# Last steps of an expert layer, and the three seams around it, divided by token half; GpSimd makes two low parts

**Profile.** The page is one execution under the profiler, slowest core; times in us unless marked ns, Lnnn a source line. Parts: engine busy times, 40 slices in busy tenths (PEclk is TensorE's granted clock), DMA queues, the critical chain, the costliest instruction groups (busy, mean ns, idle before and its releaser), DMA issues.

```text
span 3041.9 us, 32615 instructions
## 1 busy us (share of the span) xinstructions
PE 2676.2 (88%) x12294; PEld 1923.2 (63%) x12294; DVE 1725.7 (57%) x2213; ACT 886.3 (29%) x962; POOL 550.3 (18%) x532
## 2 busy tenths in 40 slices
PE   8999999787777777777777879999999999999998
PEld 8999878632223222222222338998788888888886
DVE  5556557835555555555565464544656555655445
ACT  5333431111011111111111014534434444444443
POOL 0000003544444333333343320000000000000000
PEclk9999999999999999999999989999999999999999
DMA  7554578999999999999999985544455555555553
GB/s 252 174 167 159 174 235 338 391 407 421 422 421 422 422 422 422 422 422 422 422 422 421 409 326 166 167 143 162 138 194 161 186 192 191 184 190 192 193 191 141
DMA packets 222153, 859.95 MB, mean 283 GB/s; under 512 B 17648, under 2 KB 24176, under 8 KB 149232
## 3 DMA queue, kind: packets, MB, share of 16 engines
q0 software_dynamic: 73728, 536.90, 42.7%
q1 hardware_dynamic: 148336, 321.80, 31.6%
HBM read 856.56 MB, written 2.10 MB: 282 GB/s over the span
## 4 chain that ended last, share of the span: by engine, by line
PE 60%; DMA 30%; DVE 5%; issue 3%; ACT 1%; POOL 1%; POOLq 0%; DVEq 0%; ACTq 0%
DMA vb<-in_peer_v,vidx 28%; PE PS L542 11%; PE PS L2240 8%; PE PS L2407 8%; PE PS L544 6%; PE PS L571 4%; PE PS L575 4%; PE PS L573 4%; PE PS L589 4%; PE PS L591 4%; PE PS L593 4%; DMA ub<-in_peer_u,uidx 2%; DVE ub L1652 1%; DVE wl L458 1%; ACT wh L453 1%
## 5 line engine op out<-in xcount | busy, mean ns | idle before, releaser
L2240 PE MATMUL PS<-vb,diag 128*128 128x512 f32 x1920 | 887.1, 607 | 282.5 <-DMA vb<-in_peer_v,vidx 282.4
L458 DVE TENSOR_TENSOR wl<-raw,wh 128x2048 fp32r<-128x2048 f32 x274 | 628.2, 2293 | 683.8 <-ACT wh L453 683.3
L2240 PEld LDWEIGHTS PS<-vb,diag 128*128 128x128 f32 x1920 | 349.2, 191 | 820.2 <-issue 442.8
L1652 DVE CUSTOM_DVE_ANT_0 ub<-ub,RES 128x2048 f32<-128x2048 f32 x256 | 586.7, 2293 | 490.1 <-DMA ub<-in_peer_u,uidx 489.1
L453 ACT CAST wh<-raw 128x2048 fp32r<-128x2048 f32 x274 | 522.5, 1907 | 806.6 <-PE PS L544 261.8
L542 PE MATMUL PS<-XHL,wh 128*128 128x512 f32 x1408 | 488.2, 391 | 0.0
L544 PE MATMUL PS<-XHL,wl 128*128 128x256 f32 x1408 | 394.2, 280 | 0.0
L810 POOL DMA_INDIRECT ub<-in_peer_u,uidx x256 | 280.3, 1095 | 601.2 <-DVE uidx L1636 479.7
L810 POOL DMA_INDIRECT vb<-in_peer_v,vidx x240 | 250.3, 1043 | 618.6 <-PE PS L2240 592.3
L1087 ACT ACTIVATE diag<-ident,ew 128x128 f32<-128x128 f32 x246 | 94.3, 399 | 848.4 <-PE PS L2240 844.2
L571 PE MATMUL PS<-XHL,wh 128*128 128x256 f32 x1152 | 329.5, 286 | 4.8 <-DVE XHL L1350 3.2
(11 more groups left out here) (357 smaller groups left out, 2195.3 us busy)
## 6 DMA issues: line engine op xcount, KB each, us to landing
raw<-in_w_in SPq DMA_DIRECT2D x112, 1024.0 KB, 5.1
raw<-in_w_ffn_gate SPq DMA_DIRECT2D x44, 1024.0 KB, 5.2
raw<-in_w_ffn_up SPq DMA_DIRECT2D x44, 1024.0 KB, 5.1
raw<-in_w_ffn_down SPq DMA_DIRECT2D x44, 1024.0 KB, 4.8
raw<-in_w_out SPq DMA_DIRECT2D x32, 1024.0 KB, 5.0
raw<-in_peer_wq SPq DMA_DIRECT2D x10, 1024.0 KB, 6.2
wq_early<-in_peer_wq SPq DMA_DIRECT2D x6, 1024.0 KB, 9.0
ub<-in_peer_u,uidx POOLq DMA_INDIRECT x256, 16.4
```

Of the source, the lines that this page charges most:

```text
L458: dve.tensor_tensor(wl[u % 2][:], raw[u][:], wh[u % 2][:].bitcast(F32), ALU.subtract).then_inc(lo_full[u % 2], 1)
L1652: dve.tensor_tensor_reduce(ub[k % RING][:], ub[k % RING][:], RES[:, tb, :], 1.0, 0.0, ALU.mult, ALU.add, dots[:, tb, k:k + 1]).then_inc(S. ...
L2240: m = pe.matmul(PS[:, 4 * tb + b, :], diag[:, k, :], vb[k % RING][:, b * W:(b + 1) * W], start=False, stop=False, skip_group_check=True)
```

**Old kernel.**

| what | value |
|---|---|
| median of three runs | 3044.12 us |
| profiled execution, its own time | 3043.81 us |
| its span | 3041.9 us |
| TensorE matmul busy | 2676.2 us (88%) |
| VectorE busy | 1725.7 us (57%) |
| ScalarE busy | 886.3 us (29%) |
| GpSimd busy | 550.3 us (18%) |
| gathers (software DMA queue) | 536.90 MB, 42.7% of 16 engines' span |

**Computes.**

```python
# block 1: mixer, then the expert layer (8 heads x 16 experts of 16384, per token)
h = layernorm(ALPHA * h + mix @ w_out)
q = (h @ wq); s = q . keys; 16 best pairs per head -> eid, gate = softmax(top)
act = gelu(sum_d u[eid] * h)               # u rows: 2048 floats per token and expert
ff  = sum over heads, experts (gate * act) * v[eid]
h = layernorm(ALPHA * h + ff)
# block 2
x = h; h = rmsnorm(x)
proj = h @ w_in_2                          # 14 slabs of 512 columns; the first read is i_a ("value slab")
x = x + mixers(proj) @ w_out_2
h = rmsnorm(x)
x = x + (silu(conv(h @ w_gate)) * (h @ w_up)) @ w_down
return rmsnorm(x)
```

**Patch.**

1. Division of the last step: DVE_ROWS has 9 rows instead of 10, PE_ROWS 7 instead of 6; LAG is 8 instead of 12; GpSimd issues the last rows later among the v rows of the step before.
2. Value slab: all four units have buffers of their own (units 2 and 3, called 3 and 4 in the change's title, in the u buffers); ScalarE makes their high parts between the two norms, GpSimd their low parts; TensorE does half 0 of all four units before it turns half 1.
3. Three seams. Last slab of each output projection: all units held, half 0's product is complete before half 1's, and the norm is done by halves. For the third norm the first two FFN units are also done by halves. In the last slab of the down projection half 0 is done over all units first, and the last norm and its stores are done by halves and quarters.
4. The first v rows are gathered before the wait for the third step's indices; two score products and one Gelu stand in another order.

```diff
-DVE_ROWS = (0, 1, 2, 3, 8, 10, 12, 13, 14, 15)
+DVE_ROWS = (0, 1, 2, 5, 9, 12, 13, 14, 15)
-LAG = 12
+LAG = 8
+    def value_hi(u):
+        return (wh[0], wh[1], ubr[0], ubr[2])[u]
+    def value_lo(u):
+        return (wl[0], wl[1], ubr[1], ubr[3])[u]
+    def value_high(act, u):
+        act.wait_ge(raw_full[u], (S_IN2 + 1) * 16)
+        act.copy(value_hi(u)[:], raw[u][:]).then_inc(hi_full[u % 2], 1)
+    def value_low(pool, u):
+        pool.wait_ge(hi_full[u % 2], S_IN2 * 2 + 2)
+        pool.tensor_tensor(value_lo(u)[:], raw[u][:], value_hi(u)[:].bitcast(F32),
+                           ALU.subtract).then_inc(lo_full[u % 2], 1)
...
# gpsimd
+        for k in range(RING):
+            v_row(0, 0, k, True)
         wait_alone(pool, S.uidx_ready, 3, S.pool_passed)
...
-        for j, k in enumerate(range(TOPK - LAG, TOPK)):
+        for k, rows in ((8, ()), (9, ()), (10, (0,)), (11, (1,)), (12, ()), (13, ()), (14, (2,)), (15, range(3, TOPK))):
             v_row(LAST - 1, 0, k, False)
-            if j % 2:
-                last_row(j // 2)
-        for k in range(LAG // 2, TOPK):
-            last_row(k)
+            for j in rows:
+                last_row(j)
+        pool.wait_ge(*last_used(9))
+        pool.wait_ge(S.acc_done, 4)
+        for u in (2, 3):
+            value_low(pool, u)
...
# scalar
-        for tb in range(TB):
-            root(6 + 2 * tb, rstd[:, tb:tb + 1])
-            z_squares(tb)
-            root(7 + 2 * tb, rstd[:, tb:tb + 1])
-            x_hi(act, 1, 4 * tb, 4 * tb + 4)
+        root(6, rstd[:, 0:1])
+        z_squares(0)
+        root(7, rstd[:, 0:1])
+        x_hi(act, 1, 0, 4)
+        act.wait_ge(*last_used(10))
+        value_high(act, 2)
+        root(8, rstd[:, 1:2])
+        value_high(act, 3)
+        z_squares(1)
+        root(9, rstd[:, 1:2])
+        x_hi(act, 1, 4, 8)
...
# vector
-        for k in range(4):
+        for k in (0, 1, 2):
             last_row(k)
         dve.wait_ge(S.v_done, LAST * TOPK)
...
         second_norms(0)
-        last_row(8)
+        last_row(5)
         x_lo(dve, 1, 0, 4)
-        last_row(10)
-        last_row(12)
+        for k in (9, 12, 13, 14):
+            last_row(k)
...
         dve.wait_ge(S.ffsum, 4)
-        last_row(13)
-        last_row(14)
         dve.wait_ge(*last_sem(15))
...
+        def third_norm(tb):
+            dve.wait_ge(S.out_half, 3 + tb)
...
+            for q in range(4):
+                y = slice(q * W, q * W + W)
+                dve.scalar_tensor_tensor(NRM[:, tb, y], RES[:, tb, y], r1, GAIN[:, y], ALU.mult,
+                                         ALU.mult).then_inc(S.nrm_part, 1)
+        third_norm(0)
+        split_lo(dve, S_FF, 0)
+        split_lo(dve, S_FF, 1)
+        x_lo(dve, 2, 0, 4)
+        third_norm(1)
+        x_lo(dve, 2, 4, 8)
...
+        last_adds(0)
+        last_root(0)
+        for q in range(4):
+            last_scale(0, q)
+        last_adds(1)
...
+        last_root(1)
+        for q in (2, 3):
+            last_scale(1, q)
...
# tensor
+        def value_tokens(u, tb):
+            y = slice(tb * P, tb * P + P)
+            for c in range(UC):
+                d = u * UC + c
+                for x, w in ((XH, value_hi), (XH, value_lo), (XL, value_hi)):
+                    m = pe.matmul(tm_out(0)[:, tb, :], x[:, d, y], w(u)[:, c, :], start=d == 0 and x is XH and w is value_hi,
+                                  stop=d == DC - 1 and x is XL, skip_group_check=True)
+            return m
         pe.wait_ge(S.xt_lo, 12)
-        for u in range(2):
-            pe.wait_ge(lo_full[u], 2 * S_IN2 + 1)
-            mm_tokens(pe, u, 0, 0)
+        for u in range(UNITS):
+            pe.wait_ge(lo_full[u % 2], 2 * S_IN2 + u // 2 + 1)
+            value_tokens(u, 0)
         turn_quarters(1)
-        for u in range(2):
+        for u in range(UNITS):
             pe.wait_ge(S.xt_lo, 13 + u)
-            mm_tokens(pe, u, 0, 1).then_inc(w_free[u], 1)
-        for u in range(2, UNITS):
-            pe.wait_ge(lo_full[u % 2], 2 * S_IN2 + 2)
-            pe.wait_ge(S.xt_lo, 13 + u)
-            mm_unit(pe, u, 0, False).then_inc(w_free[u % 2], 1)
+            m = value_tokens(u, 1)
+            if u in (0, 3):
+                m.then_inc(w_free[u % 2], 2)
...
+        def wide_tokens(u, tb):      # 64 products for units 0 and 1, each of the low ones 128 columns wide
+            y = slice(tb * P, tb * P + P)
+            for t in range(4):
...
+                for c in range(UC):
+                    x = slice(t * P, t * P + P)
+                    d = u * UC + c
+                    pe.matmul(o[:, :, y], wh[u][:, c, x], XHL[:, d, :, y], start=d == 0 and tb == 0, stop=False,
+                              skip_group_check=True)
+                    m = pe.matmul(low_out(0)[:, t, y], wl[u][:, c, x], XH[:, d, y], start=False, stop=False,
+                                  skip_group_check=True)
```

More of the change, by code:

```diff
@@ L237, in build @@
         final = sem("final")
+        final_act = sem("final_act")
+        last_scale = sem("last_scale")
     base = (nc.sbuf_base + 63) // 64 * 64
@@ L486, in lead, with run_slabs @@
         split(eng, s0, 1)
[L488 removed]
+    def run_slabs(eng, split, s0, n, events, ahead=False, done=2):
         for i in range(2, 4 * n + 2):
[L493 removed]
+            if done <= i < 4 * n + ahead:
                 split(eng, s0 + i // 4, i % 4)
@@ L527, in low_out, with pe_wide_slab, wide_unit @@
         return PS[:, 4 * buf:4 * buf + 4, T:2 * T]
-    def pe_wide_slab(pe, half, buf, x_in=None):
+    def pe_wide_slab(pe, half, buf):
         pe.wait_ge(evac[buf], half)
-        o, low = wide_out(buf), low_out(buf)
[L533 to L546, removed]
+        for u in range(UNITS):
+            pe.wait_ge(lo_full[u % 2], half * 4 + buf * 2 + u // 2 + 1)
+            wide_unit(pe, u, buf).then_inc(w_free[u % 2], 1)
+    def wide_unit(pe, u, buf):
+        k = u % 2
+        o, low = wide_out(buf), low_out(buf)
+        for t in range(4):
+            for c in range(UC):
+                x = slice(t * P, t * P + P)
+                d = u * UC + c
+                pe.matmul(o[:, t, :], wh[k][:, c, x], XHL[:, d, :, :].rearrange("p a n -> p (a n)"),
+                          start=d == 0, stop=False, skip_group_check=True)
+                m = pe.matmul(low[:, t, :], wl[k][:, c, x], XH[:, d, :], start=False,
+                              stop=d == DC - 1, skip_group_check=True)
+        return m
     def pe_slab(pe, half, buf, cm, events=None, slab=None, x_in=None):
@@ L603, in bank4 @@
         return PS[:, b, :].rearrange("p (c n) -> p c n", n=P)
-    def turn_x(pe, n, src):
-        for tb in range(TB):
[L609 to L614, removed]
     def x_wide(d):
@@ L625, in h_bank, with x_bank @@
         return bank4((g + 4) % 8)
+    def x_bank(n, g):
+        return bank4(g if n == 1 else 4 + g % 4)
     def x_hi(act, n, g0=0, g1=8):
@@ L776, in _ @@
                 load_unit(sp, i + S_DOWN, u, wdn[ds(i * UNITS + u, 1)].rearrange("o p b n -> (o p) b n"))
-        sp.wait_ge(S.tm_ready, 4)
+        sp.wait_ge(S.nrm_part, 16)
         sp.dma_start(GAIN[:], row(inp["final_norm_gain_2"], D)).then_inc(S.norm_in, 16)
[L779 to L782, removed]
+        rows = out[0].rearrange("(b p) d -> b p d", p=P)
+        sp.wait_ge(S.final, 4)
+        sp.dma_start(rows[0], RES[:, 0, :]).then_inc(S.stored, 16)
+        for q, ready, value in ((2, S.final, 5), (0, S.final_act, 1), (3, S.final, 6), (1, S.final_act, 2)):
+            sp.wait_ge(ready, value)
+            sp.dma_start(rows[1][:, q * W:(q + 1) * W], RES[:, 1, q * W:(q + 1) * W]).then_inc(S.stored, 16)
+        sp.wait_ge(S.stored, 16 * 5)
     @block.gpsimd
@@ L854, in _ @@
             u_row(1, 1, k, False)
+        for k in range(RING):
+            v_row(0, 0, k, True)
         wait_alone(pool, S.uidx_ready, 3, S.pool_passed)
[L856 to L859, removed]
+        u_row(2, 0, 0, False)
+        between = {5: 1, 6: 2, 8: 3, 9: 4, 11: 5, 12: 6, 14: 7}
+        for k in range(RING, TOPK):
             v_row(0, 0, k, True)
-            for j in between.get(k, ()):
-                u_row(2, 0, j, False)
+            if k in between:
+                u_row(2, 0, between[k], False)
         for k in range(LAG, TOPK):
@@ L998, in bound_exp @@
             act.activation(lb1[:], lb1[:], ACT.Exp).then_inc(S.lb_exp, 1)
-        run_slabs(act, split_hi, S_OUT, 3, plan([(1, 2, bound_exp), (2, 2, keys_turned)]), 2)
-        split_hi_held(act, S_OUT + 3, 2)
-        split_hi_held(act, S_OUT + 3, 3)
+        run_slabs(act, split_hi, S_OUT, 3, plan([(1, 2, bound_exp), (2, 2, keys_turned)]), 1)
+        for u in range(1, UNITS):
+            split_hi_held(act, S_OUT + 3, u)
         root(4, rstd[:, 0:1])
@@ L1076, in _ @@
         scores_out(9)
+        act.wait_ge(S.dots_ready, 2)
+        act.activation(acts[:, 1, :], dots[:, 1, :], ACT.Gelu).then_inc(S.gelu_ready, 1)
         def weigh(n, tb, gelu=True, rows=range(TOPK)):
@@ L1222, in _ @@
```

(189 more changed lines are left out.)

32 lines of the change are left out of this document (13 added, 19 removed).

**After the run.** The kernel needs nearly the same time, 0.41% less.

The changed kernel took 3030.54 us (median of five runs, 3028.84 to 3032.85) beside 3043.49 us for the kernel before (3041.02 to 3044.79): ratio 0.9959, 95% interval 0.9946 to 0.9973. It is faster by 13 us, half of what was forecast and just above the range. A second set of eight runs of the unchanged changed kernel gave 3030.02 us and the ratio 0.9958 (0.9946 to 0.9971). The profiled execution took 3030.54 us with a span of 3028.5 us.

A forecast was written before the change was run, and what follows sets the result against it. Expert-layer gathers at 422 GB/s were taken to set the pace, leaving gains at the entry and where TensorE runs dry. Exit 12 + third norm 3 + end 9 + entry 1.5 = 25.5 us, so 3019 us, range 3006 to 3030 us.

The forecast's parts named there:

- What bounds the kernel: Expert layer: the gathers set the pace at 422 GB/s, DMA share 1.01; the middle stays, gains lie at entry and three seams.
- the step named as the way to a slower kernel: Expert layer: LAG 8 makes each of 16 steps wait some 2 us; with slow narrow products and GpSimd blocking VectorE, 3055 us.
- Exit of the expert layer: Around half 1's norm, where TensorE waits 19.2 us: overlapped work and an earlier norm, less GpSimd's cost, gain 12 us.
- 4.5 us of split waits saved: Exit of the expert layer: some 4.5 us of TensorE's waiting for high and low parts go.
- The hold-up: Exit of the expert layer: GpSimd's two low parts, 4 to 5 us each, may hold up VectorE's passes: minus 5 us.
- The 7 us from the nearer v rows and the new division: Exit: LAG 8 brings half 0's last v rows three 2.5 us gathers nearer, VectorE has one row less; norm 7 us earlier.
- 5.5 us of work move into the wait: Exit of the expert layer: 24 products of half 0 at 0.227 us each run during TensorE's wait for half 1's norm.
- Third norm: Before the FFN: 6.7 us wait overlapped and 2 us of transposes, less 32 more narrower low products: net 3 us.
- The fear: First two FFN units by halves: in the slower case, the narrow low products run at a quarter of the rate.
- The end: After TensorE's last product at 3025.92: 16.0 us to the span's end shrink to about 7 us by halves and quarters, gain 9 us.
- Entry: Entry of the expert layer, where the page shows 391 and 407 GB/s: gain 1 to 2 us.

**Where the prediction held and where it failed.**

**What bounds the kernel: right.** The forecast said that the gathers of the expert layer run at 422 GB/s before and after and that gains lie only at its entry, its exit, the third norm and the end. In the traces 320 MB in the middle of that layer (from 128 to 448 of 512 MB, 2^20 bytes each) take 795.5 us before and 795.4 us after. So the step named as the way to a slower kernel, that a shorter lag makes every step wait for its v row, did not happen. All leads arose at the seams.

**Main cause of the measured outcome.** The changed kernel took 3030.5 us, forecast were 3019 us. Each seam's overlap works, and together the seams gain 22.7 us of the forecast 25.5 us: 3.6 at the first output projection, 2.8 at the entry, 5.4 at the exit, 6.2 at the third norm, 4.7 at the end. Then 9.3 us are given back in the FFN, for which the forecast had no term and which the change does not touch in form: its pairs of a high (512 columns) and a low product (256 columns) take 353.3 ns instead of 346.7 ns, 1376 times (the slow and the fast rhythm below). That leaves 13.4 us between the two spans. A kernel that differs only by a pause on TensorE at the start of the FFN ran its pairs at 346.7 ns in its profile and took 3026.2 us, although the pause itself costs 6 us.

**Exit of the expert layer: forecast 12 us, measured 5.4 us.** The forecast was 5.5 us of products moved into the wait, 4.5 us of split waits saved, half 1's norm 7 us earlier, and 5 us lost to VectorE being held up by GpSimd. Against the traces and runs:
- The hold-up was named with the right mechanism and too small: VectorE's passes grew by 7.9 us in the trace, at two GpSimd passes of 4.8 us. With these two passes cut to 16 columns, the kernel took 3022.3 us instead of 3030.5 us and the centring passes fell from 6.98 to 2.74 us. That run also took away most of TensorE's 14.0 us of waiting for the low parts, so the 8.2 us are not the hold-up alone. The Trainium skill ("SBUF — State Buffer", section "SBUF: two separate sides") says that a VectorE instruction with two SBUF inputs and a GpSimd instruction that reads SBUF take one port pair in turn, each for its whole length. The trace agrees: the quarter of 0.7 us that began behind GpSimd's start took 4.4 us and ended 0.5 us behind GpSimd's pass.
- The 7 us from the nearer v rows and the new division were too many. From the last packet of the gathers to the first turn of half 1 (its transposes on TensorE) it was 19.9 us before. With the low parts on VectorE, so with no hold-up, it was 16.8 us, which is 3.1 us better. The rest of the earlier finish came from gathers that ended earlier. In the changed kernel it was 24.1 us.
- The step in words, "5.5 us of work move into the wait", held in part. The 24 products ran at half clock between waits for the low parts and took 10.6 us, and the last of them ended at 1821.1 us, just as half 1 was turned (1821.16 us): TensorE itself was ready no sooner than VectorE. With the low parts on VectorE and those products behind the wait again the kernel took 3029.5 us beside 3030.0 us. Moving them to GpSimd bought nothing net.

**Third norm: forecast 3 us, measured 6.2 us.** The forecast was 6.7 us of waiting and 2 us of transposes saved, less the cost of the first two FFN units by halves. It counted 32 more low products; there are 32 more high ones of half the width too. The fear was narrow low products at a poor rate. In the trace of the changed kernel (timeline of TensorE at the start of the FFN):

```profile
2275.16 0.34 PE L2473 MATMUL PS<-XHL,wh 128*128 128x256 f32 x1
...
2275.33 0.22 PE L2475 MATMUL PS<-XHL,wl 128*128 128x128 f32 x1
2275.39 0.34 PE L2473 MATMUL PS<-XHL,wh 128*128 128x256 f32 x1
...
2275.56 0.22 PE L2475 MATMUL PS<-XHL,wl 128*128 128x128 f32 x1
2275.62 0.34 PE L2473 MATMUL PS<-XHL,wh 128*128 128x256 f32 x1
```

A pair of half width starts every 0.23 us against 0.35 us for a full one. Two units by halves are 64 x 0.23 = 14.7 us instead of 32 x 0.35 = 11.2 us, 3.5 us more. The same overlap removed the 6.7 us wait and ran the transposes of both halves at full clock, some 1.9 us for 16. Before, they stood behind the wait at half clock (chain):

```profile
2293.49 6.12 PE PS L612 x32
```

So 6.7 + 2.3 - 3.5 = 5.5 of the 6.2 us are accounted for. The forecast had the wait and the transposes about right; the mis-sized term is the cost of the halves, 5.7 us in its sum (6.7 + 2 - 3) and 3.5 us in the trace.

**Nothing was forecast for the FFN, and it cost 9.3 us.** This is the step that made the total wrong: the forecast summed the seams and had no term for the pace of the stages between them. The one profile before the change was in the fast rhythm throughout its FFN, so no row of it hinted at a second one. What the runs tell:
- Where TensorE goes into the FFN without a pause (the changed kernel, 13 runs in 3028.2 to 3032.9 us; the same with 16 columns on GpSimd, 4 runs in 3021.8 to 3023.7 us; the same with low parts on VectorE, 6 of 7 runs in 3029.4 to 3031.6 us) the times lie in one band, and all four profiles show 353.3 ns.
- Where TensorE pauses there (both halves awaited; a pause before the third unit; that pause with 16 columns on GpSimd) 13 runs fall into two bands about 9 us apart, nine of them in the lower one (one of these, 3024.3 us, lies between). Three of these runs were profiled: one is fast (346.7 ns), two are slow (353.3 ns). The kernel before, which waits there for its whole norm, has both bands as well: beside the experiments 11 of its 22 runs took over 3047 us (median 3049.8) and 11 under 3045 us (median 3040.6), and its profile (3043.8 us) is at 346.7 ns. All five runs that the change was first measured against lie under 3045 us; against the upper band the changed kernel would be 19 us faster instead of 13 us.
- In the profile with the pause alone the clock was at half for 5 us behind the pause; in the kernel before, PEclk was 0.66 in the window from 2290 to 2300 us. In the changed kernel it stayed at 1.00 through the FFN's start. The two slow profiles with a pause have a spell at half clock as well, so neither the pause nor the spell decides it alone.

So entering the FFN without a pause goes with the slow rhythm in nearly every run, and a pause goes with the fast one in about two runs of three. Why the rhythm differs is open. That the changed kernel's seam sets it is supported by the pause experiments and not fully shown: only profiled runs show their rhythm, the other runs are put into a band by their time. The products themselves are the same in both programs, with the same operands, order and waits in the loop.

**The end: forecast 9 us, measured 4.7 us.** The forecast took 3025.92 us as the end of TensorE's last product and 16.0 us from there to the end. That moment is the start of half 0's adds; the last product ends at 3028.6 us, so the tail was 13.3 us. The chain line gives when the adds began, not when TensorE stopped. After, the tail is 3028.5 - 3019.9 = 8.6 us instead of the estimated 7: from 3023.66 us on the stores of the last quarters take the rest, 4.8 us. So the tail before was taken 2.7 us too long and the tail after 1.6 us too short, 4.3 us of gain together.

**Entry: forecast 1 to 2 us, measured 6.4 us.** The last slab of the first output projection ends 3.6 us earlier, and the v rows gathered ahead seem to fill the gathers' gaps: DMA moved 374 GB/s from 640 to 660 us before and 420 GB/s after. No run has one of the entry's edits alone, so which of them gives the 2.8 us behind the first seam is not shown. The forecast had no term for the first seam.

**What to carry to other kernels.**

An idle engine is only free if it does not share something with the engine on the critical chain: put GpSimd's elementwise passes where VectorE has no pass with two SBUF operands waiting, and charge each overlap with what is left of GpSimd's pass (3.7 and 4.2 of 4.8 us here). Work moved into a wait ran at half clock here: check that it ends before the wait does. Take the start of a tail from the engine that stops last, not from the first line of the chain behind it. When a change's seams gain and the total does not follow, compare the pace of the stages that were not touched: 2% on a TensorE-bound stage of 480 us is as much as a whole seam.

**What the runs showed that was not expected.**

- In these profiles TensorE has two steady rhythms for the same stream of 512- and 256-column products at full clock: 391 ns for every high product (346.7 ns a pair), or 395, 398 and 403 ns in turn, within 1 ns (353.3 ns a pair). The one a run starts with lasted to the end of the FFN, 22 slabs, in every profile. Streams of equal products do not show it: 512-column ones (the down projection) start every 226.7 ns on average in the traces of both kernels, 256-column ones every 120 ns.
- GpSimd subtracts 128x2048 floats in 4.8 us, VectorE in 2.3 us.
- A pair of a 256- and a 128-column product with new weights for each starts every 0.23 us, against 0.35 us for a pair of 512 and 256: half the columns in two thirds of the time.
